# Eleven more column tiles per layer in split products, with most of their rests formed by GpSimd

## The diff under test

Eleven of the fourteen plain tiles per layer become split ones; three stay plain (the first two, and the one of scan step 1). The high and low parts of the input are formed right behind the memory products. In layer 0 GpSimd forms the input's low part and the rests of the first three split input tiles; in layer 1 VectorE forms the input's low part and two of these rests, and GpSimd one. In both layers GpSimd forms seven more rests between the scan's steps. ScalarE makes eleven more high parts per layer. `merged` gets a place of its own in the scratch layout, and two scrap outputs move there.

```diff
-        SPLIT = [*range(KV_TILES), *range(KV_TILES + 2 * (SSM_COLS_ + 1), MIX_TILES)]
+        WHOLE = (KV_TILES, KV_TILES + 1, KV_TILES + 5)
+        SPLIT = [i for i in range(MIX_TILES) if i not in WHOLE]
+        SCAN_SPLIT = SPLIT.index(KV_TILES + 4)
+        POOL_SPLIT = (range(KV_TILES, SCAN_SPLIT + NJ // 2), range(SCAN_SPLIT, SCAN_SPLIT + NJ // 2))
...
+                def weights_low(i):
+                    m, n = l * len(SPLIT) + i, BASE[l] + SPLIT[i]
+                    pool.wait_ge(sem("mixer_hi_ready"), m + 1)
+                    nc.gpsimd.tensor_tensor(ring_lo[:, n % R, :], ring[:, n % R, :], high_of(m).bitcast(F32),
+                                            ALU.subtract).then_inc(sem("mixer_lo_by_gpsimd"), 1)
+
+                if l == 0:
+                    pool.wait_ge(sem("input_hi_ready"), 1)
+                    nc.gpsimd.tensor_tensor(xT_lo[:], hT[:], xT_hi[:].bitcast(F32), ALU.subtract).then_inc(
+                        sem("input_lo_ready"), 1)
+                for i in POOL_SPLIT[l][:len(POOL_SPLIT[l]) - NJ // 2 + 1]:
+                    weights_low(i)
                 for v in range(NJ // 2):
                     w = wv[v % 2]
                     pool.wait_ge(sem("states_turned"), NJ // 2 * l + v + 1)
                     nc.gpsimd.tensor_tensor(w[:, :, 0, :], wc[:, :, 0, :], wp[:, :, 1, :], ALU.subtract)
                     nc.gpsimd.tensor_tensor(w[:, :, 1, :], wc[:, :, 1, :], wp[:, :, 0, :], ALU.add).then_inc(
                         sem("states_ready"), 1)
+                    if v + 1 < NJ // 2:
+                        weights_low(SCAN_SPLIT + v + 1)
...
-                part(n + 2, 0, 2, (hT,), KT)
+                pe.wait_ge(sem("input_lo_ready"), l + 1)
+                part(n + 2, 0, 2, xT, KT)
...
-                part(n + 2, 1, 2, (hT,), KT)
+                part(n + 2, 1, 2, xT, KT)
                 for v in range(NJ // 2):
                     if v + 1 < NJ // 2:
                         rotated_input(v + 1)
-                    part(n_in + 2 * (2 + v // 2), v % 2, 2, (hT,), KT)
+                    part(n_in + 2 * (2 + v // 2), v % 2, 2, (hT,) if n_in + 4 + v - BASE[l] in WHOLE else xT, KT)
                     state_output(v)
-                columns(n_in + 2 * SSM_COLS, 2, (hT,), KT)
+                columns(n_in + 2 * SSM_COLS, 2, xT, KT)
...
+                act.wait_ge(sem("transposed_used"), batches_to(l, "h"))
+                nc.scalar.activation(flat(xT_hi), flat(hT), ACT.Copy).then_inc(sem("input_hi_ready"), 1)
+                weights_high(l)
                 if l > 0:
                     tables(l)
                 act.wait_ge(sem("x_rs"), 2 * l + 1)
                 take_columns(z[:, :, 0:BANK])
+                weights_high(l)
...
                 if l == 0:
                     tables(l)
+                weights_high(l)
                 take_columns(z[:, :, BANK:2 * BANK])
+                weights_high(l)
...
+                    elif n * 2 <= NJ // 2 + 2:
+                        weights_high(l)
                     take_columns(z[:, :, n * BANK:(n + 1) * BANK])
+                    if 2 < n < SSM_COLS:
+                        weights_high(l)
...
                 if l > 0:
                     dve.wait_ge(sem("x_ready"), l)
+                    weights_low(l, 2)
+                    dve.wait_ge(sem("input_hi_ready"), l + 1)
+                    V.tensor_tensor(xT_lo[:], hT[:], xT_hi[:].bitcast(F32), ALU.subtract).then_inc(
+                        sem("input_lo_ready"), 1)
                     weights_low(l, 2)
                     return
...
                 skip_path(l, KS - 1)
+                weights_low(l)
...
-                dve.wait_ge(sem("input_hi_ready"), l + 1)
-                dve.wait_ge(*mixer_use(l, SPLIT[KV_TILES] - 1))
-                V.tensor_tensor(xT_lo[:], hT[:], xT_hi[:].bitcast(F32), ALU.subtract).then_inc(
-                    sem("input_lo_ready"), 1)
                 weights_low(l, 2)
```

More of the change, by code:

```diff
@@ L101, in decoder_trunk @@
         end_hi, end_lo = end_halves[:, 0], end_halves[:, 1]
+        xT_lo = renamed("xT_lo", [P, KD, SEQ], F32R)
         h = sb("h", [P, C, D])
-        xT_lo = renamed("xT_lo", [P, KD, SEQ], F32R)
+        merged = renamed("merged", [P, C, D], F32)
         hT = sb("hT", [P, KD, SEQ])
@@ L266, in decoder_trunk @@
         sig = z[:, :, K0:K0 + SSM]
-        merged = h
         b_raws = (z[:, 1, GATE0:GATE0 + 2 * NJ * GCH].rearrange("p (r j c) -> p r j c", r=2, j=NJ), b_raw_next[:])
@@ L325, in decoder_trunk, with high_of, low_count, low_done @@
         SSM_COLS_ = 2 + NJ // 2 // 2
-        SPLIT = [*range(KV_TILES), *range(KV_TILES + 2 * (SSM_COLS_ + 1), MIX_TILES)]
+        WHOLE = (KV_TILES, KV_TILES + 1, KV_TILES + 5)
+        SPLIT = [i for i in range(MIX_TILES) if i not in WHOLE]
+        SCAN_SPLIT = SPLIT.index(KV_TILES + 4)
+        POOL_SPLIT = (range(KV_TILES, SCAN_SPLIT + NJ // 2), range(SCAN_SPLIT, SCAN_SPLIT + NJ // 2))
+        def high_of(m):
+            i = m % len(SPLIT)
+            return hi_m[:, (i if i < KV_TILES else i + 1) % 2, :]
+        def low_count(l, i, by_pool):
+            return sum((j in POOL_SPLIT[k]) == by_pool for k in range(l + 1)
+                       for j in range(len(SPLIT) if k < l else i + 1))
+        def low_done(m):
+            l, i = divmod(m, len(SPLIT))
+            by_pool = i in POOL_SPLIT[l]
+            return sem("mixer_lo_by_gpsimd" if by_pool else "mixer_lo_ready"), low_count(l, i, by_pool)
         def mixer_use(l, i):
@@ L615, in split_weights @@
                 split_tiles[0] += 1
-                pe.wait_ge(sem("mixer_lo_ready"), m + 1)
-                return (hi_m[:, m % 2, :].rearrange("p (k n) -> p k n", n=width),
+                pe.wait_ge(*low_done(m))
+                return (high_of(m).rearrange("p (k n) -> p k n", n=width),
                         ring_lo[:, n % R, :].rearrange("p (k n) -> p k n", n=width))
@@ L1145, in weights_high @@
                     if m - l * len(SPLIT) >= 2:
-                        act.wait_ge(*mixer_use(l, SPLIT[m - l * len(SPLIT) - 2]))
-                    nc.scalar.activation(hi_m[:, m % 2, :], ring[:, n % R, :], ACT.Copy).then_inc(
+                        act.wait_ge(*mixer_use(l, SPLIT[m - l * len(SPLIT) - (1 if i == SPLIT[KV_TILES] else 2)]))
+                    nc.scalar.activation(high_of(m), ring[:, n % R, :], ACT.Copy).then_inc(
                         sem("mixer_hi_ready"), 1)
@@ L1289, in mixer @@
                         last.then_inc(sem("mk_ready"), 1)
-                        act.wait_ge(sem("qk_squared"), l + 1)
-                        nc.scalar.activation(flat(xT_hi), flat(hT), ACT.Copy).then_inc(sem("input_hi_ready"), 1)
                         weights_high(l, 2)
@@ L1301, in mixer @@
                                                 lambda c, hd: rqk[:, c, i * HEADS + hd:i * HEADS + hd + 1],
-                                                lambda c, hd: hi_m[:, c, (i * HEADS + hd) * HD:(i * HEADS + hd + 1) * HD])
+                                                lambda c, hd: merged[:, c, hd * HD:(hd + 1) * HD])
                             if i == 1:
@@ L1306, in mixer @@
                         head_squares(kv, 0, XD, XH, lambda c, hd: rm[:, 1, c, hd:hd + 1],
-                                     lambda c, hd: xT_hi[:, XH + hd, c * XD:(c + 1) * XD]).then_inc(sem("mk_squared"), 1)
+                                     lambda c, hd: merged[:, c, hd * XD:(hd + 1) * XD]).then_inc(sem("mk_squared"), 1)
                 for i in range(0, HEADS // 2, 2):
@@ L1613, in weights_low @@
                 for _ in range(count):
+                    while split_tiles[0] - l * len(SPLIT) in POOL_SPLIT[l]:
+                        split_tiles[0] += 1
                     m = split_tiles[0]
@@ L1617, in weights_low @@
                     dve.wait_ge(sem("mixer_hi_ready"), m + 1)
-                    V.tensor_tensor(ring_lo[:, n % R, :], ring[:, n % R, :], hi_m[:, m % 2, :].bitcast(F32),
+                    V.tensor_tensor(ring_lo[:, n % R, :], ring[:, n % R, :], high_of(m).bitcast(F32),
                                     ALU.subtract).then_inc(sem("mixer_lo_ready"), 1)
```

## What the kernel has to compute

```python
h = rmsnorm(x, norm_mix[i])
z = h @ w_in[i]                       # 1024 x 6400: 12.5 column blocks of 512
y_ssm = ssm_branch(z[..., :c0], ...) @ w_ssm_out[i]
y_att = dilated_attention(z[..., c0:c1], z[..., c1:c2], z[..., c2:c3], ...) @ w_att_out[i]
mem_n = rmsnorm(mem, norm_mem[i])
y_mem = memory_attention(z[..., c3:c4], mem_n, w_mem_kv[i], ...) @ w_mem_out[i]
g = sigmoid(z[..., c4:]).reshape(bsz, L, N_BRANCH, D)
x = x + (g[..., 0, :] * y_ssm + g[..., 1, :] * y_att + g[..., 2, :] * y_mem) @ w_o[i]
x = x + (swiglu(...) if i % 2 == 0 else moe_swiglu(...))

# inside ssm_branch
bu = einsum('blgc,gpc->blgp', u, b_bar)          # complex
_, states = lax.associative_scan(combine, (a_el, bu), axis=1)
y = einsum('blgp,gcp->blgc', states, c).real + d_skip * u
```

## The kernel as it stood

| | us |
|---|---|
| median of 3 runs (lowest, highest) | 1849.85 (1848.96, 1852.17) |
| the profiled execution, time | 1850.51 |
| its span | 1848.7 |
| TensorE busy | 1808.8 (98%) |
| VectorE busy | 1450.4 (78%) |
| ScalarE busy | 1134.8 (61%) |
| GpSimd busy | 81.9 (4%) |
| plain tiles (line 640), 448 instructions | 198.3 |

### Its profile

How to read it: one execution, slowest core, us unless ns; L and a number is a source line. 1 busy time by engine, 2 the same in 40 slices (tenths; PEclk the granted TensorE clock), 3 DMA queues, 4 the chain that set the end, 5 groups by cost and what they waited for, 6 DMA issues and landing times.

```text
span 1848.7 us, 22873 instructions
## 1 busy us (share of the span) xinstructions
PE 1808.8 (98%) x8203; PEld 1410.4 (76%) x8203; DVE 1450.4 (78%) x1288; ACT 1134.8 (61%) x1214; POOL 81.9 (4%) x115
## 2 busy tenths in 40 slices
PE   7999999999999999998999999999999999999997
PEld 5446888888874468787888888888888888888886
DVE  7996547676837865467898898888888988988986
ACT  5336463654351375636777786777777867777774
POOL 1123000100001310000000000000000000000000
PEclk9999999999999999998999999999999999999999
DMA  7333434765543334375999999999999999999994
GB/s 226 117 119 129 137 115 159 222 205 182 171 148 114 118 133 135 116 251 205 372 365 330 371 353 343 376 345 353 371 326 372 357 339 368 348 353 373 357 369 168
DMA packets 227312, 476.54 MB, mean 258 GB/s; under 512 B 15996, under 2 KB 40696, under 8 KB 227256
## 3 DMA queue, kind: packets, MB, share of 16 engines
q1 hardware_dynamic: 226872, 474.99, 72.5%
q0 software_dynamic: 288, 0.79, 0.2%
q10 hardware_dynamic: 96, 0.02, 0.0%
HBM read 474.71 MB, written 1.05 MB: 257 GB/s over the span
## 4 chain that ended last, share of the span: by engine, by line
PE 91%; DVE 4%; issue 1%; SPq 1%; ACT 1%; DMA 1%; DVEq 0%; ACTq 0%
PE ps L605 24%; PE ps L607 24%; PE ps L606 24%; PE ps L640 9%; PE ps L1005 2%; PE ps L1026 1%; PE ps L806 1%; PE ps L778 1%; DVE lo L1990 1%; PE ps L726 1%; DVE x L2164 1%; PE ps L739 1%; PE ps L593 1%; DVE t L1840 1%; PE ps L789 1%
## 5 line engine op out<-in xcount | busy, mean ns | idle before, releaser
L1990 DVE TENSOR_TENSOR lo<-ring_e,hi 128x2048 fp32r<-128x2048 f32 x336 | 767.7, 2291 | 110.3 <-ACT hi L1400 110.1
L1400 ACT ACTIVATE hi<-ring_e 128x2048 fp32r<-128x2048 f32 x336 | 644.1, 1918 | 184.9 <-PE ps L607 184.7
L605 PE MATMUL ps<-hi,xe_hi 128*128 128x512 f32 x896 | 356.0, 397 | 2.0 <-DVE lo L1990 2.0
L607 PE MATMUL ps<-hi,xe_lo 128*128 128x512 f32 x896 | 349.8, 390 | 0.0
L606 PE MATMUL ps<-lo,xe_hi 128*128 128x512 f32 x896 | 349.6, 390 | 0.0
L640 PE MATMUL ps<-ring,hT 128*128 128x512 f32 x448 | 198.3, 597 | 0.0
L605 PEld LDWEIGHTS ps<-hi,xe_hi 128*128 128x128 f32 x896 | 168.4, 188 | 39.0 <-DVE lo L1990 5.7
L607 PEld LDWEIGHTS ps<-hi,xe_lo 128*128 128x128 f32 x896 | 168.4, 188 | 36.1
L606 PEld LDWEIGHTS ps<-lo,xe_hi 128*128 128x128 f32 x896 | 168.6, 188 | 33.0
L605 PE MATMUL ps<-hi,aT_hi 128*128 128x512 f32 x464 | 181.8, 392 | 0.0
L607 PE MATMUL ps<-hi,aT_lo 128*128 128x512 f32 x464 | 181.0, 390 | 0.0
(11 more groups left out here) (354 smaller groups left out, 2335.2 us busy)
## 6 DMA issues: line engine op xcount, KB each, us to landing
ring_e<-in_moe_w_gate SPq DMA_DIRECT2D x112, 1024.0 KB, 5.8
ring_e<-in_moe_w_up SPq DMA_DIRECT2D x112, 1024.0 KB, 6.1
ring_e<-in_moe_w_down SPq DMA_DIRECT2D x112, 1024.0 KB, 5.7
ring<-in_w_in SPq DMA_DIRECT2D x50, 1024.0 KB, 5.1
ring<-in_ffn_w_gate SPq DMA_DIRECT2D x22, 512.0 KB, 4.0
ring<-in_ffn_w_up SPq DMA_DIRECT2D x22, 512.0 KB, 5.1
ring<-in_ffn_w_down SPq DMA_DIRECT2D x11, 1024.0 KB, 5.1
ring<-in_w_mem_kv SPq DMA_DIRECT2D x8, 1024.0 KB, 5.1
```

The lines of the kernel that those rows point to most:

```text
L605: nc.tensor.matmul(o, x_hi, w_hi, start=first, stop=False, skip_group_check=True)
L607: return nc.tensor.matmul(o, x_lo, w_hi, start=False, stop=end, skip_group_check=True)
L1400: nc.scalar.activation(hi[:, m % H, :], src, ACT.Copy).then_inc(sem("hi_ready"), 1)
L1990: last = V.tensor_tensor(lo[:, m % H, :], src, hi[:, m % H, :].bitcast(F32), ALU.subtract)
```

## Measured

Slower: a run takes 4.0% more time than it did.

The kernel takes 1924.1 us after the change, against 1849.4 us before: a ratio of 1.0403, 95% interval 1.0391 to 1.0416, or 75 us slower. The forecast was 1914 us, between 1868 and 1938.

A forecast was written before the change was run, and what follows sets the result against it. VectorE, as full as TensorE in the scan, was taken to bound it, held up by GpSimd's reads. Layer 0's +41 us and layer 1's +23 made +64 on 1850: 1914 us, between 1868 and 1938.

The forecast's parts named there:

- Layer 0's tables: Before layer 0's scan: three GpSimd operations of 5 us beside VectorE's tables add 15 us.
- VectorE as full as TensorE in the scan: In the scan: VectorE takes 8.8 us per step against TensorE's 9.1, so little of TensorE's 30 us saving counts.
- The sign of contention: VectorE with two SBUF inputs stands still while GpSimd reads, so a rest costs nearly its whole length; slower 0.81.
- The price of a rest in the scan: Each GpSimd rest between scan steps costs 3.7 us: seven add 26 us in layer 0, eight add 30 in layer 1.
- one more wait that was forecast: Layer 0's first scan step waits for a rest behind the tables' sines, adding 4 us.
- The regained idle time: Behind the last scan step, about 3.5 us return per layer, plus 3.5 where TensorE opens layer 1's scan.

## Review

### Why the prediction was right

The forecast added 41 us in layer 0 and 23 in layer 1 and came to 1914 us; the profiles show 45.3 and 29.0 more, and the kernel took 1924.1 us.

**The main cause.** A GpSimd subtraction of 128x2048 with its operands in SBUF stops VectorE's operations with two SBUF inputs for almost as long as it runs. Ten rests (a rest is a tile less its high part) in layer 0, eight in layer 1, and the input's low part in layer 0 went to GpSimd, and VectorE was already full in the scan, so that every stop made it longer. With nothing added to the old kernel but fourteen idle GpSimd subtractions of 128x2048, the time rose from 1848.9 to 1910.7 us, 4.4 us each; with memsets in their place, which keep GpSimd busy for longer but read nothing, it stayed at 1849.6 us. In the new kernel, with zeros written in the place of GpSimd's rests, the time fell from 1924.1 to 1848.5 us. The memsets that write these zeros are also shorter than the rests (1.8 us against 4.5), but three in a row, 5.5 us, in the old kernel were just as free: it is the reading that makes the loss in the scans. Layer 0's tables, beside which the first three of GpSimd's operations run, grew by another 13.0 us.

The Trainium skill says the same in "SBUF — State Buffer", section "Who interferes with whom": "A DVE instruction with two SBUF inputs contends with a GpSimd instruction that reads SBUF, not with one that only writes it". By the Trainium skill's same page, section "SBUF: two separate sides", the one that starts first keeps the shared ports for its whole instruction. For additions and subtractions the runs agree on each part: an addition of 0.68 us took 5.01 beside a rest of 4.98 us, 0.69 us beside memsets, and a GpSimd operation of 1.27 us took 3.28 when VectorE came first. GpSimd's power of 48 numbers in each partition does not fit: it reads SBUF and runs for 8.04 us, and a VectorE subtraction of 128x2048 beside it kept its 2.28 us.

**VectorE as full as TensorE in the scan: right.** TensorE had no gap before, and the chain that ended last ran over it. Yet VectorE's steps took 8.8 us against 9.1 on TensorE, and with the tiles split and zeros in the place of GpSimd's rests the scan of layer 0 still took 71 us, against 70.5. The 1.4 us that each of 22 split tiles saves TensorE were worth nothing: 1848.5 against 1848.9 us.

**The sign of contention: right.** It was read from one VectorE addition that took 0.83 us where a GpSimd operation ended 0.28 us after its start, and 0.69 where GpSimd had ended before. A difference of 0.14 us in a short overlap stood for a stop of over 4 us in a long one: thin evidence, which the runs then bore out.

**The price of a rest in the scan: somewhat low.** It was put at 3.7 us of VectorE's time, since part of a rest might run behind the products that read PSUM. It was 4.4 us for the idle subtractions, and 4.0 for layer 1's eight rests, of which the first overlapped VectorE's two-input work for only 3.0 us. GpSimd mostly starts a rest just when the PSUM products have ended, and the stop begins at once. The scans grew by 34.1 and 32.1 us, where 30 were forecast for each. Layer 0's 34.1 hold one more wait that was forecast: its first rest comes behind ScalarE's sines, GpSimd turns to the scan's states only after it, and the second step took 17.1 us where the others took about 13.1.

**Layer 0's tables: about right.** Forecast +15 for three GpSimd operations beside VectorE's tables of sines and cosines, measured +13.0. The tables include an operation with a single SBUF input (a constant subtracted from 4096 elements in each partition, 2.29 us before and 6.50 after), which the forecast had counted in without a row for it. Such an operation is a case of its own: with zeros for the rests, one of its kind took 1.27 us instead of 0.43 beside a memset, which only writes.

**The regained idle time: too high.** VectorE's idle time of 7 us behind the last step was put down to TensorE, and half of it was to come back in the kernel's time. VectorE's idle time did shrink, from 7.05 to 4.62 us in layer 0 and from 7.44 to 4.61 in layer 1, but the stretch to the first attention slot by only 1.8 and 2.3 us, and with just the idle subtractions added by 0.5 us in layer 0 and not at all in layer 1. What was left out is a second chain: behind the last scan step GpSimd takes 8.0 us for a power of 48 numbers in each partition and 2.2 for one of 8; ScalarE then scales the keys, makes two high parts and copies the transposes. This chain ran beside VectorE's own and was about as long: in the new kernel the chain that ended last follows VectorE in layer 0 and GpSimd and ScalarE in layer 1. The gain is near the 1.9 us that ScalarE saves there, as its high copy of the input has moved ahead of the scan; that this makes it is argued, not shown. In layer 1 TensorE was to open the scan 3.5 us earlier; it was 0.9, since ScalarE's input copy and first high part now stand ahead of its sines, the high part waits 1.9 us for its tile's DMA, and TensorE waits for ScalarE. Most of the errors went the same way, and the forecast was 10 us too low.

**The clock: not a cause in the scan.** The granted clock fell to 0.78 in layer 0's scan, after TensorE had begun to wait for VectorE, and was 1.00 with the zero rests. The chain in the scan runs over VectorE, so the slower products cost next to nothing there: with the idle subtractions alone the clock was 0.91, and a step took the same 13.1 us. Behind the scan the last output products took 1.93 us, where they took 1.06 before.

### What to carry to other kernels

Before work is moved to GpSimd beside a full VectorE, count the GpSimd operations that read large SBUF tiles as VectorE time: here a subtraction that took VectorE 2.3 us cost it 4.4 us once it was on GpSimd, and keeping all nineteen on VectorE was 42 us faster. Neither placement won: VectorE was already full in the scan, and the kernel without the change was faster than both. A full TensorE does not mean that it is the limit; compare the step of each engine, and look at what starts behind the last step, before idle time is counted as slack. An engine's idle time names whom it waited for, but a second chain of the same length may run beside it.

### What the runs showed of the hardware

- A GpSimd subtraction of 128x2048 float32 takes 4.5 us when it waits for nothing, 2.2 ns per element, and VectorE's takes 2.29 us. A GpSimd memset of the same size takes 1.80 us.
- VectorE's scans with a broadcast first operand are stopped too. Four of them took 2.44 us alone and 6.66 from 110.12 us on in the kernel after, beside a rest that began at 109.50.
- A VectorE operation with one SBUF input and constants is stopped by a memset as well: 128x512 took 1.27 us instead of 0.43 beside one, and the memset took 3.28 us instead of 1.80 where a VectorE operation of this kind over 128x4096 had begun first. Beside the next memset, VectorE's sixteen table operations with two SBUF inputs kept their 6.42 us.
- The stop is handed over between instructions. When VectorE's first addition was already waiting at the end of GpSimd's short operation, it went first (0.84 us), and the rest, issued meanwhile, then held up the second addition for 5.01 us. VectorE did not keep its turn for its next instruction.
- GpSimd's power took 8.04 us for 48 elements per partition, and VectorE's two-input operations beside it kept their length, although the power reads SBUF too. From the kernel after, GpSimd and then VectorE; all sixteen of VectorE's operations of 768 elements there took between 0.94 and 0.96 us, whether the power was running or not.

```profile
188.11 8.04 POOL L570 TENSOR_TENSOR rqk<-rqk,half_neg 128x48 f32<-128x48 f32 x1
...
190.14 2.28 DVE L1662 TENSOR_TENSOR ring_lo<-ring,hi_m 128x2048 fp32r<-128x2048 f32 x1
```
